# The order of the far tokens' first layer norm in a hybrid decoder step on eight cores

## The chip, the cores and the metric

The kernel runs on one Trainium2 chip, on all of its 8 NeuronCores, each with its own program data and without exchange between them. The metric is the device time of one execution in microseconds, that of the slowest core, as the median of several runs. Lower is better.

## What is computed

One step of a decoder layer for a prompt of 1024 tokens and 8 samples of 4 tokens each. The part that this case is about is the first of its norms, with the feed-forward half-step in front of it and the key projection behind it:

```python
x = layer_norm(ALPHA * x + 0.5 * swiglu_half(x, p['w_ff1_up'], p['w_ff1_down']), p['ln1_g'], p['ln1_b'])
h = jnp.einsum('btd,de->bte', x, p['w_in'])
q, k, v, conv_in, gates = jnp.split(h, SPLIT_POINTS, axis=-1)
...
def layer_norm(x, g, b):
    mu = jnp.mean(xf, axis=-1, keepdims=True)
    var = jnp.mean(jnp.square(xf - mu), axis=-1, keepdims=True)
    y = (xf - mu) * lax.rsqrt(var + LN_EPS) * g + b
```

After it come stick-breaking attention of 16 heads over the keys and values, a convolution branch with a projection `pb` of its own, a mix of both, a second norm, a second feed-forward half-step and a third norm. All of it is in float32, to float32 accuracy.

## The kernel before

**Who does what.** Each core owns 128 prompt tokens and 4 sample tokens, and computes for itself the keys and values of all prompt tokens before its own. These are in two groups: the near ones, kept with the own tokens in a group `a` of 388 columns, and the far ones, a group `b` of TB = 640 columns, which is worked in two halves `c` of CH = 320 columns (`BOTH[c]`). Features lie on the 128 partitions, in KB = 8 blocks `kb`.

**Weights.** They come as tiles of 128 x 1024 float32 (512 KB), in one order (`stream()`) through a ring. Most are split in two parts, a high part in the matmul's fast float32 format, cast by ScalarE (line 457, `highs_to`), and the low rest, by VectorE or GpSimd (line 462, `lows_dve`, `lows_to`). Three landing places `raw` take the tiles; a place is loaded again once the low part of its tile is made, and the load is issued by SyncE in the order of the stream. Activations are split too (`xb[:, 0]` high, `xb[:, 1]` low), and a product is three matmuls: high x high, high weight x low, low weight x high. Tiles of the projection `pb`, among others, are used whole; a float32 matmul with a whole tile, or with the averaging matrix `avg`, leaves two records in the trace.

**The order of the work** is written out by hand, engine by engine, and each engine runs its own list in order; semaphores alone hold them together. `ffa_*` is the first feed-forward half-step of group `a`, `ffb_*` that of group `b` with other work laid between, `gap_*` the stretch of this case, `far_*` the keys, values and attention of the far tokens (the far steps, `STEPS`), `mix_*` and `ff2_*` the rest.

**The gap.** `gap_pe` first runs the last pair of down tiles of group `b` (`down`, line 1506), half 0 and then half 1, block by block; VectorE adds each result to `acc_b` (line 1630). The norm is over features, that is over partitions and blocks. GpSimd adds up the eight blocks of a half (line 1569, into `tmb[:, 2]`), TensorE multiplies the sum by `avg`, which leaves the mean in every partition (`mean(c)`, line 1512, bank 4 for both halves), VectorE subtracts it block by block (`centre`, line 1636), ScalarE squares each block (`squares`, line 1582), TensorE adds the squares up by eight matmuls with `avg` in bank 5 (`var`, line 1519), ScalarE makes 1/sqrt by Ln and Exp (`rstd`, lines 1586 and 1588). Then `finish(c)` on VectorE scales a block (line 1646), ScalarE writes its high part to `xb` (`high_x`, line 1593), VectorE the low part (line 1652), and TensorE runs the two first key tiles over it (`keys`, line 1526; six matmuls for a block of a half). The first step of the far steps, step 0, is line 1702 (key tile 2).

Squares lie in four places in `tmb[:, 0:2]`, taken in turn, so that the square number `n` waits for the matmul that reads number `n - 4`. TensorE's list behind the last down matmul is: the fourth projection tile (`pb_pe(pe, PB_EARLY)`, line 550), four squares of half 0, the mean of half 1, the other four squares, the fifth and the sixth projection tile, then the key blocks of half 0, with two square matmuls of half 1 behind each of the blocks 2 to 5, then the key blocks of half 1:

```python
for kb in range(KB):
    pe.wait_ge(S["b_x1_lo"], kb + 1)
    keys(0, (0, 1), kb)
    if 2 <= kb < 6:
        var(1, (2 * kb - 4, 2 * kb - 3))
```

The mean of half 1 waits in the list until half 0 is centred, since both means use bank 4. The sixth projection tile uses the bank of the fourth, and waits (`pb_wait`) until VectorE has multiplied that result into `sig_b` (`pb_dve`, line 1485). ScalarE casts the weight tiles of the first keys between the squares, VectorE makes their low parts between the centrings.

Of the kernel before, what the change touches and what calls it, by code (L numbers as in the profile page):

```python
# [9 lines left out]
F32 = mybir.dt.float32  # L10
# [278 lines left out]
def build(nc, A, O):  # L289
    with ExitStack() as top:  # L290
        S = {n: top.enter_context(nc.semaphore(n)) for n in SEMS}

        def sb(name, shape, dt=F32, ctx=top):
            return ctx.enter_context(nc.sbuf_tensor(name, shape, dt))
# [47 lines left out]
        with ExitStack() as c:  # L342
            ghb, glb = sb("ghb", [P, 3, TB], F32R, c), sb("glb", [P, 3, TB], F32R, c)
            tmb = sb("tmb", [P, 4, TB], F32, c)
        with ExitStack() as c:
            vb_all = sb("vb_all", [P, FAR, D], F32, c)
            lsq = sb("lsq", [P, KB, NQ], F32, c)
            assert FAR * D + KB * NQ <= GB
# [141 lines left out]
        def tile_ready(pe, n):  # L490
            if not split(n):
                return landed(pe, n)
            sem, count = low_done(n)
            pe.wait_ge(S[sem], count)
# [3 lines left out]
        def highs_to(act, end):  # L498

            for n in range(highs[0], min(end, W_END)):  # L500
                high_act(act, n)
            highs[0] = max(highs[0], end)
# [969 lines left out]
        def pb_pe(pe, t):  # L1472
            if t == 0:
                pe.wait_ge(S["conv_kept"], 1)
            pb_wait(pe, t)
            if t < PB_EARLY:
                pe.wait_ge(S["az_done"], 2 * min(PB_SLOTS[t] - PAIR_SLOT, KB - 1) + 2)
            elif t == PB_EARLY:
                pe.wait_ge(S["a_at"], H)
                pe.wait_ge(S["a_o"], KB)  # L1480
            whole_linear(pe, PLACE["pb", t], pb_bank(t), conv_y)
# [8 lines left out]

        def square_slot(n):

            return tmb[:, n % 4 // 2, BOTH[n % 2]]

        KEYS_BANK = {(0, 0): 0, (0, 1): 1, (1, 0): 2, (1, 1): 3}

        def gap_pe(pe):
            n = PLACE["db", FT - 2]

            def down(c, d):  # L1500
                idx = KB * c + d
                if idx >= 4:
                    pe.wait_ge(S["acc_b"], DONE + idx - 3)
                for k in range(2):
                    for i, (w, x) in enumerate(((high, ghb), (high, glb), (low, ghb))):
                        mm = pe.matmul(ps[:, idx % 4, 0:CH], w(n + k, d * P, (d + 1) * P), x[:, (FT - 2 + k) % 3, BOTH[c]],  # L1506
                                       start=(k == 0 and i == 0), stop=(k == 1 and i == 2))
                mm.then_inc(S["down_out"], 1) if idx < 2 * KB - 1 else mm.then_inc(S["w_used"], 2)

            def mean(c):  # L1510
                pe.wait_ge(S["b_sum"], (KB - 1) * (c + 1))
                pe.matmul(ps[:, 4, 0:CH], avg[:, :], tmb[:, 2, BOTH[c]], start=True, stop=True).then_inc(S["b_mean"], 1)

            def var(c, some):
                if c:
                    pe.wait_ge(S["b_log"], c)
                for kb in some:
                    pe.wait_ge(S["b_sq"], KB * c + kb + 1)
                    pe.matmul(ps[:, 5, 0:CH], avg[:, :], square_slot(KB * c + kb), start=(kb == 0), stop=(kb == KB - 1)) \
                        .then_inc(S["b_sqsum"], 1)  # L1520

            def keys(c, some, kb):
                for m in some:
                    tile = PLACE["kb", m]
                    for k, (w, x) in enumerate(((high, 0), (high, 1), (low, 0))):
                        mm = pe.matmul(ps[:, KEYS_BANK[c, m], 0:CH], w(tile, kb * P, (kb + 1) * P), xb[:, x, kb, BOTH[c]],
                                       start=(kb == 0 and k == 0), stop=(kb == KB - 1 and k == 2))
                    if kb == KB - 1:
                        mm.then_inc(S["kb_out" if c == 0 else "w_used"], 1)

            tile_ready(pe, n)
            tile_ready(pe, n + 1)
            pe.wait_ge(S["prod_lo"], 2 * FT)
            pe.wait_ge(S["silu_done"], 2 * FT)
            pe.wait_ge(S["prod_done"], 2 * FT)
            for c in range(2):
                for d in range(KB):
                    down(c, d)
                    if c and d == 4:
                        pe.wait_ge(S["az_done"], H)  # L1540
                        pe.wait_ge(S["pb_done"], PB_EARLY)
                        mean(0)
            pb_pe(pe, PB_EARLY)
            var(0, range(4))
            pe.wait_ge(S["b_cent"], KB)
            mean(1)
            var(0, range(4, KB))
            pb_pe(pe, PB_EARLY + 1)
            pb_pe(pe, PB_EARLY + 2)
            pe.wait_ge(S["acc_b"], DONE + 2 * KB)  # L1550
            tile_ready(pe, PLACE["kb", 0])
            tile_ready(pe, PLACE["kb", 1])
            for kb in range(KB):
                pe.wait_ge(S["b_x1_lo"], kb + 1)
                keys(0, (0, 1), kb)
                if 2 <= kb < 6:
                    var(1, (2 * kb - 4, 2 * kb - 3))
            for kb in range(KB):
                pe.wait_ge(S["b_x1_lo"], KB + kb + 1)
                keys(1, (0, 1), kb)  # L1560
# [12 lines left out]
        def gap_act(act):  # L1573
            nc.scalar.preload_act_table_set("natural_log_exp_and_others")

            def squares(c, some):
                for kb in some:
                    n = KB * c + kb
                    act.wait_ge(S["b_cent"], n + 1)
                    if n >= 4:  # L1580
                        act.wait_ge(S["b_sqsum"], n - 3)
                    act.activation(square_slot(n), acc_b[:, kb, BOTH[c]], ACT.Square).then_inc(S["b_sq"], 1)

            def rstd(c):
                act.wait_ge(S["b_sqsum"], KB * (c + 1))
                act.activation(tmb[:, 2, BOTH[c]], ps[:, 5, 0:CH], ACT.Ln, bias=eps[:, 0:1]).then_inc(S["b_log"], 1)
                act.wait_ge(S["b_log"], c + 1)
                act.activation(tmb[:, 3, BOTH[c]], tmb[:, 2, BOTH[c]], ACT.Exp, scale=-0.5).then_inc(S["b_rstd"], 1)

            def high_x(c, some):  # L1590
                for kb in some:
                    act.wait_ge(S["b_scaled"], KB * c + kb + 1)
                    act.activation(xb[:, 0, kb, BOTH[c]], acc_b[:, kb, BOTH[c]], ACT.Identity, bias=lnp[:, 1, kb:kb + 1]) \
                        .then_inc(S["b_x1_hi"], 1)

            def keep(c, m):
                if c == 0:
                    act.wait_ge(S["kb_out"], m + 1)
                else:
                    act.wait_ge(S["w_used"], used("kb", m))  # L1600
                act.copy(kb_all[:, m, BOTH[c]], ps[:, KEYS_BANK[c, m], 0:CH]).then_inc(S["kb_kept"], 1)

            highs_to(act, PLACE["pb", PB_EARLY] + 3)
            squares(0, range(4))
            highs_to(act, PLACE["kb", 0] + 1)
            squares(0, range(4, KB))
            highs_to(act, PLACE["kb", 1] + 1)
            rstd(0)
            for kb in range(KB):
                high_x(0, (kb,))  # L1610
                squares(1, (kb,))
                if kb == 3:
                    highs_to(act, PLACE["kb", 1] + 2)
            rstd(1)
            highs_to(act, PLACE["kb", 1] + 3)
            high_x(1, range(KB))
            for m in range(K_FIRST):
                keep(0, m)
            for m in range(K_FIRST):
                keep(1, m)  # L1620

        def gap_dve(dve):
# [10 lines left out]
            def centre(c, kb):  # L1633
                dve.wait_ge(S["b_mean"], c + 1)
                dve.wait_ge(S["acc_b"], DONE + KB * c + kb + 1)
                dve.tensor_tensor(acc_b[:, kb, BOTH[c]], acc_b[:, kb, BOTH[c]], ps[:, 4, 0:CH], ALU.subtract) \
                    .then_inc(S["b_cent"], 1)

            def finish(c):
# [20 lines left out]
                        centre(0, d - 5)  # L1660
            for kb in range(3, KB):
                centre(0, kb)
            pb_dve(dve, PB_EARLY)
            lows_dve(dve, PLACE["kb", 0] + 1)
            for kb in range(4):
                centre(1, kb)
            lows_dve(dve, PLACE["kb", 1] + 1)
            for kb in range(4, KB):
                centre(1, kb)
            finish(0)  # L1670
            pb_dve(dve, PB_EARLY + 1)
            finish(1)
            pb_dve(dve, PB_EARLY + 2)
            lows_dve(dve, PLACE["kb", 1] + 3)
# [575 lines left out]
```

## Time and profile before

| | us |
|---|---|
| median of 3 runs | 1308.43 (lowest 1308.41, highest 1393.58) |
| the profiled execution | 1308.31 |
| span of its slowest core (6), first to last instruction | 1306.5 |
| spans of all eight cores | 1303.3 to 1306.5 |
| TensorE busy | 1287.8 (99% of the span) |
| VectorE, ScalarE, GpSimd busy | 666.5, 486.6, 333.2 |
| granted TensorE clock, mean of each core | 0.997 to 0.999 of full |

All times are of the profile of core 6, from the start of its span. An engine's busy time says how full it is, not whether it is waited for; for that there are TensorE's idle times with their releasers. The end of a matmul's record is modelled and overlaps the next one's start, so durations on TensorE are taken from start to start. On VectorE and ScalarE, too, a following instruction with no wait starts up to 0.1 us ahead of the end of the one before.

### The profile page before, as it was taken

What the parts mean: (1) busy time and instruction counts of PE and PEld (TensorE: products, weight loads), DVE (VectorE), ACT (ScalarE), POOL (GpSimd) and SP (SyncE); (2) the same over time, 40 slices, a digit from 0 to 9 for tenths busy, and PEclk for the clock granted to TensorE, in tenths of its full rate; (3) what the DMA queues carried; (4) which work ended last, traced back from release to release, by engine and by line L of the source; (5) the groups of instructions that cost most, each with busy time, mean ns of one, the idle gap of its engine ahead of it and who ended that gap; (6) DMA issues with size and microseconds to landing.
All of it is one profiled execution on the core that took longest, in us unless ns stands there. A gap on an engine that the chain in (4) does not pass through costs nothing.

```text
span 1306.5 us, 21873 instructions; the slowest of 8 cores (1303.3 to 1306.5 us)
## 1 busy us (share of the span) xinstructions
PE 1287.8 (99%) x9103; PEld 1250.9 (96%) x9103; DVE 666.5 (51%) x1134; ACT 486.6 (37%) x711; POOL 333.2 (26%) x176
## 2 busy tenths in 40 slices
PE   8999999999999999999999999999999999999997
PEld 8999999999999999999999998998998999999997
DVE  4224222223676785767851431468666877325443
ACT  5333442323553352533522322256435555301001
POOL 2655655457102001020034625213140000001000
PEclk8999999999999999999999999999999999999999
DMA  6653344342344342543474424112121212497992
GB/s 196 191 162 122 117 131 129 113 129 65 110 150 131 114 149 80 176 132 114 149 177 145 120 65 145 65 65 65 49 101 63 81 33 66 159 294 233 291 291 88
DMA packets 52345, 171.75 MB, mean 131 GB/s; under 512 B 7956, under 2 KB 10644, under 8 KB 52248
## 3 DMA queue, kind: packets, MB, share of 16 engines
q1 hardware_dynamic: 46448, 158.29, 38.1%
q0 software_dynamic: 2304, 8.39, 2.0%
q10 hardware_dynamic: 3496, 3.69, 1.4%
q8 instruction: 72, 1.18, 0.4%
q14 instruction: 25, 0.20, 0.1%
HBM read 167.92 MB, written 2.42 MB: 130 GB/s over the span
## 4 chain that ended last, share of the span: by engine, by line
PE 94%; DVE 3%; issue 1%; ACT 1%; DMA 0%; DVEq 0%; ACTq 0%
PE ps L524 39%; PE ps L846 11%; PE ps L550 9%; PE ps L651 7%; PE ps L537 4%; PE ps L1711 4%; PE ps L992 3%; PE ps L1702 3%; PE ps L1978 3%; PE ps L539 2%; PE ps L1506 1%; PE ps L630 1%; PE ps L1773 1%; PE ps L1757 1%; PE ps L1228 1%
## 5 line engine op out<-in xcount | busy, mean ns | idle before, releaser
L462 POOL TENSOR_TENSOR wl<-raw,wh 128x1024 fp32r<-128x1024 f32 x117 | 282.6, 2429 | 587.2 <-ACT wh L457 587.0
L457 ACT CAST wh<-raw 128x1024 fp32r<-128x1024 f32 x202 | 208.5, 1046 | 338.4 <-PE ps L524 121.3
L524 PE MATMUL ps<-xb,wh 128*128 128x320 f32 x1408 | 265.9, 311 | 0.0
L524 PEld LDWEIGHTS ps<-xb,wh 128*128 128x128 f32 x1408 | 220.3, 188 | 4.6 <-issue 4.0
L524 PE MATMUL ps<-xa,wh 128*128 128x388 f32 x800 | 207.0, 340 | 0.0
L524 PE MATMUL ps<-xb,wl 128*128 128x320 f32 x704 | 160.5, 309 | 0.0
L524 PEld LDWEIGHTS ps<-xa,wh 128*128 128x128 f32 x800 | 145.3, 188 | 0.0
L524 PE MATMUL ps<-xa,wl 128*128 128x388 f32 x400 | 135.3, 338 | 0.0
L462 DVE TENSOR_TENSOR wl<-raw,wh 128x1024 fp32r<-128x1024 f32 x85 | 103.2, 1223 | 39.6 <-ACT wh L457 39.2
L524 PEld LDWEIGHTS ps<-xb,wl 128*128 128x128 f32 x704 | 117.7, 188 | 0.0
L923 DVE TENSOR_TENSOR acc_b<-acc_b,ps 128x640 f32<-128x640 f32 x80 | 65.6, 821 | 98.1 <-PE ps L846 98.1
L846 PE MATMUL ps<-ghb,wh 128*128 128x320 f32 x320 | 99.5, 311 | 0.5 <-DVE acc_b L923 0.5
L846 PE MATMUL ps<-ghb,wl 128*128 128x320 f32 x320 | 98.9, 309 | 0.0
L846 PE MATMUL ps<-glb,wh 128*128 128x320 f32 x320 | 98.9, 309 | 0.0
L718 DVE SCALAR_TENSOR_TENSOR tma<-tma,ps 128x388 f32<-128x388 f32 x22 | 12.3, 559 | 146.5 <-PE ps L524 141.6
L1077 DVE SCALAR_TENSOR_TENSOR taps<-glu,wdw,taps 128x162 f32<-128x162 f32 x224 | 83.6, 449 | 0.0
L537 PE MATMUL ps<-xa,wh 128*128 128x264 f32 (+1 forms) x320 | 79.3, 338 | 0.0
L524 PEld LDWEIGHTS ps<-xa,wl 128*128 128x128 f32 x400 | 75.1, 188 | 0.0
L539 PE MATMUL ps<-xa,wl 128*128 128x132 f32 (+1 forms) x320 | 73.5, 230 | 0.0
L904 DVE SCALAR_TENSOR_TENSOR tmb<-tmb,ps 128x640 f32<-128x640 f32 x22 | 18.1, 821 | 92.5 <-PE ps L524 92.4
L699 DVE TENSOR_TENSOR acc_a<-acc_a,ps 128x388 f32<-128x388 f32 x88 | 48.2, 557 | 31.4 <-PE ps L651 31.4
L846 PEld LDWEIGHTS ps<-ghb,wh 128*128 128x128 f32 x320 | 60.1, 188 | 2.0 <-issue 1.0
(263 smaller groups left out, 2327.3 us busy)
## 6 DMA issues: line engine op xcount, KB each, us to landing
raw<-in_w_tiles SPq DMA_DIRECT2D x226, 512.0 KB, 4.3
w_ring<-in_w_tiles SPq DMA_DIRECT2D x66, 512.0 KB, 5.5
acc_b<-in_xb_t SPq DMA_DIRECT2D x8, 320.0 KB, 4.3
raw<-in_w_tiles SPq DMA_DIRECT2D x4, 256.0 KB, 7.6
acc_a<-in_xa_t ACTq DMA_DIRECT2D x4, 194.0 KB, 7.7
acc_a<-in_xa_t SPq DMA_DIRECT2D x4, 194.0 KB, 9.9
x_scratch<-cy ACTq DMA_DIRECT2D x1, 528.0 KB, 2.7
out_k_t<-ka ACTq DMA_DIRECT2D x1, 528.0 KB
```

What stands on the lines that cost most here:

```text
L457: act.copy(high(n), place(PLACE_OF[n])).then_inc(S["w_high"], 1)
L462: eng.tensor_tensor(low(n), place(PLACE_OF[n]), high(n).bitcast(F32), ALU.subtract) \
L524: mm = pe.matmul(out, w(n, kb * P, (kb + 1) * P), x[:, part, kb, cols], start=(kb == 0 and k == 0), stop=(kb == KB - 1 and k == 2))
L537: pe.matmul(out.rearrange("p (h n) -> p h n", h=2), high(n, kb * P, (kb + 1) * P), both, start=(kb == 0), stop=False, skip_group_check=True)
L539: mm = pe.matmul(out[:, 0:width], low(n, kb * P, (kb + 1) * P), both[:, 0, :], start=False, stop=(kb == KB - 1), skip_group_check=True)
L550: mm = pe.matmul(ps[:, bank, 0:NQ], whole(n, kb * P, (kb + 1) * P), x[:, kb, :], start=(kb == 0), stop=(kb == KB - 1), skip_group_check=True)
L651: mm = pe.matmul(ps[:, 4 + d % 4, 0:TA], w(n + k, d * P, (d + 1) * P), x[:, 2 * (g % 2) + k, :], start=(k == 0 and i == 0), stop=(k == 1 a ...
L699: dve.tensor_tensor(acc_a[:, d, :], acc_a[:, d, :], ps[:, 4 + d % 4, 0:TA], ALU.add) \
L846: mm = pe.matmul(ps[:, 2 * (d % 2) + c, 0:CH], w(n + k, d * P, (d + 1) * P), x[:, (2 * g + k) % 3, BOTH[c]], start=(k == 0 and i == 0), st ...
L923: dve.tensor_tensor(duo(acc_b[:, d, :]), duo(acc_b[:, d, :]), pset(d % 2), ALU.add) \
L1077: dve.scalar_tensor_tensor(out=dst, in0=src, scalar=wdw[:, i, j:j + 1], in1=dst, op0=ALU.mult, op1=ALU.add).then_inc(S["tap_done"], 1)
L1711: mm = pe.matmul(ps[:, bank, 0:2 * P], xb[:, x, kb, part * P:(part + 1) * P], w(tile, off, off + 2 * P), start=(kb == 0 and k == 0), stop= ...
```

## The change

Five edits, all in the gap. (1) The squares of half 1 get eight places of their own, a new tile `sqb`, which lies over the hidden tiles `ghb` and `glb` of the feed-forward half-step; only half 0 still waits for its four places. (2) The mean of half 1 goes to bank 0. (3) On TensorE the variance of half 0 stands ahead of the fourth projection tile, with the mean of half 1 behind its third square, and the variance of half 1 stands as a whole behind the sixth projection tile, ahead of all keys. (4) On ScalarE the eight squares of half 0 stand together, ahead of the casts of both key tiles; three squares of half 1 stand ahead of the first high part and the others one behind each of the next; the cast of the tile of step 0 stands behind `rstd(1)`, with that of the next tile. (5) On VectorE the centrings of half 1 stand together behind those of half 0, then both low parts of key tiles, then the projection's product; the low part of the tile of step 0 stands ahead of `finish(1)` instead of behind it. GpSimd's and SyncE's lists stay as they are.

```diff
@@ -342,6 +342,8 @@
+        with ExitStack() as c:
+            sqb = sb("sqb", [P, KB, CH], F32, c)
@@ -1490,7 +1492,9 @@
         def square_slot(n):
 
-            return tmb[:, n % 4 // 2, BOTH[n % 2]]
+            return tmb[:, n % 4 // 2, BOTH[n % 2]] if n < KB else sqb[:, n - KB, :]
+
+        MEAN_BANK = (4, 0)
...
@@ -1509,7 +1513,8 @@
             def mean(c):
                 pe.wait_ge(S["b_sum"], (KB - 1) * (c + 1))
-                pe.matmul(ps[:, 4, 0:CH], avg[:, :], tmb[:, 2, BOTH[c]], start=True, stop=True).then_inc(S["b_mean"], 1)
+                pe.matmul(ps[:, MEAN_BANK[c], 0:CH], avg[:, :], tmb[:, 2, BOTH[c]], start=True, stop=True) \
+                    .then_inc(S["b_mean"], 1)
@@ -1540,21 +1545,20 @@
+            var(0, range(3))
+            mean(1)
+            var(0, range(3, KB))
             pb_pe(pe, PB_EARLY)
-            var(0, range(4))
-            pe.wait_ge(S["b_cent"], KB)
-            mean(1)
-            var(0, range(4, KB))
             pb_pe(pe, PB_EARLY + 1)
             pb_pe(pe, PB_EARLY + 2)
             pe.wait_ge(S["acc_b"], DONE + 2 * KB)
+            pe.wait_ge(S["b_cent"], 2 * KB)
+            var(1, range(KB))
             tile_ready(pe, PLACE["kb", 0])
             tile_ready(pe, PLACE["kb", 1])
             for kb in range(KB):
                 pe.wait_ge(S["b_x1_lo"], kb + 1)
                 keys(0, (0, 1), kb)
-                if 2 <= kb < 6:
-                    var(1, (2 * kb - 4, 2 * kb - 3))
@@ -1577,7 +1581,7 @@
                     act.wait_ge(S["b_cent"], n + 1)
-                    if n >= 4:
+                    if 4 <= n < KB:
                         act.wait_ge(S["b_sqsum"], n - 3)
@@ -1601,16 +1605,14 @@
             highs_to(act, PLACE["pb", PB_EARLY] + 3)
-            squares(0, range(4))
-            highs_to(act, PLACE["kb", 0] + 1)
-            squares(0, range(4, KB))
+            squares(0, range(KB))
             highs_to(act, PLACE["kb", 1] + 1)
             rstd(0)
+            squares(1, range(3))
             for kb in range(KB):
                 high_x(0, (kb,))
-                squares(1, (kb,))
-                if kb == 3:
-                    highs_to(act, PLACE["kb", 1] + 2)
+                if kb + 3 < KB:
+                    squares(1, (kb + 3,))
             rstd(1)
             highs_to(act, PLACE["kb", 1] + 3)
             high_x(1, range(KB))
@@ -1660,15 +1662,13 @@
             for kb in range(3, KB):
                 centre(0, kb)
-            pb_dve(dve, PB_EARLY)
-            lows_dve(dve, PLACE["kb", 0] + 1)
-            for kb in range(4):
+            for kb in range(KB):
                 centre(1, kb)
             lows_dve(dve, PLACE["kb", 1] + 1)
-            for kb in range(4, KB):
-                centre(1, kb)
+            pb_dve(dve, PB_EARLY)
             finish(0)
             pb_dve(dve, PB_EARLY + 1)
+            lows_dve(dve, PLACE["kb", 1] + 2)
             finish(1)
             pb_dve(dve, PB_EARLY + 2)
             lows_dve(dve, PLACE["kb", 1] + 3)
```

TensorE, from the last down matmul to the first key matmul, before:

```order
L1506 MATMUL ps<-ghb,wl 128x320
L550 MATMUL ps<-conv_y,w_ring 128x132 x8
L1519 MATMUL ps<-tmb,avg 128x320 x4
L1512 MATMUL ps<-tmb,avg 128x320
L1519 MATMUL ps<-tmb,avg 128x320 x4
L550 MATMUL ps<-conv_y,w_ring 128x132 x16
L1526 MATMUL ps<-xb,wh 128x320 x2
```

and now (`sqb` holds half 1's squares; in the new file line 1506 is 1510, 550 is 552, 1512 is 1516, 1519 is 1524, 1526 is 1531):

```order
L1510 MATMUL ps<-ghb,wl 128x320
L1524 MATMUL ps<-tmb,avg 128x320 x3
L1516 MATMUL ps<-tmb,avg 128x320
L1524 MATMUL ps<-tmb,avg 128x320 x5
L552 MATMUL ps<-conv_y,w_ring 128x132 x24
L1524 MATMUL ps<-sqb,avg 128x320 x8
L1531 MATMUL ps<-xb,wh 128x320 x2
```

All eight squares of half 0 and the mean of half 1 have moved ahead of the projection tiles, which now stand together, and all eight of half 1 stand ahead of the first key matmul.

VectorE, from the centrings behind the last addition to the first scalings, before (1636 centres, 1485 is the projection's product, 462 a weight tile's low part, 1646 scales):

```order
L1636 TENSOR_TENSOR acc_b<-acc_b,ps 128x320 x6
L1485 TENSOR_TENSOR sig_b<-sig_b,ps 128x132
L462 TENSOR_TENSOR wl<-raw,wh 128x1024
L1636 TENSOR_TENSOR acc_b<-acc_b,ps 128x320 x4
L462 TENSOR_TENSOR wl<-raw,wh 128x1024
L1636 TENSOR_TENSOR acc_b<-acc_b,ps 128x320 x4
L1646 SCALAR_TENSOR_TENSOR acc_b<-acc_b,lnp,tmb 128x320 x2
```

and now (1638 centres, 1487, 464, 1648):

```order
L1632 TENSOR_TENSOR acc_b<-acc_b,ps 128x320
L1638 TENSOR_TENSOR acc_b<-acc_b,ps 128x320 x14
L464 TENSOR_TENSOR wl<-raw,wh 128x1024 x2
L1487 TENSOR_TENSOR sig_b<-sig_b,ps 128x132
L1648 SCALAR_TENSOR_TENSOR acc_b<-acc_b,lnp,tmb 128x320 x2
L1654 SCALAR_TENSOR_TENSOR xb<-acc_b,lnp,xb 128x320
```

Fourteen centrings stand in a row, the last six of half 0 and the eight of half 1, where six and twice four stood with other work between, and the projection's product has moved from ahead of the low parts to behind them.

VectorE again, from the last low parts of half 0 to the first ones of half 1 (1646 or 1648 scales, 1652 or 1654 makes a low part of `xb`), before:

```order
L1646 SCALAR_TENSOR_TENSOR acc_b<-acc_b,lnp,tmb 128x320
L1652 SCALAR_TENSOR_TENSOR xb<-acc_b,lnp,xb 128x320 x2
L1485 TENSOR_TENSOR sig_b<-sig_b,ps 128x132
L1646 SCALAR_TENSOR_TENSOR acc_b<-acc_b,lnp,tmb 128x320 x2
L1652 SCALAR_TENSOR_TENSOR xb<-acc_b,lnp,xb 128x320
```

and now:

```order
L1648 SCALAR_TENSOR_TENSOR acc_b<-acc_b,lnp,tmb 128x320
L1654 SCALAR_TENSOR_TENSOR xb<-acc_b,lnp,xb 128x320 x2
L1487 TENSOR_TENSOR sig_b<-sig_b,ps 128x132
L464 TENSOR_TENSOR wl<-raw,wh 128x1024
L1648 SCALAR_TENSOR_TENSOR acc_b<-acc_b,lnp,tmb 128x320 x2
L1654 SCALAR_TENSOR_TENSOR xb<-acc_b,lnp,xb 128x320
```

A weight tile's low part, that of step 0, has moved in between the product and the scaling of half 1; before, it stood behind all of half 1, with that of the next tile.

## Rows read from the trace of the kernel before

**Rows 1.** The page: its first line and TensorE's busy time, share, instructions.
```profile
span 1306.5 us, 21873 instructions; the slowest of 8 cores (1303.3 to 1306.5 us)
...
PE 1287.8 (99%) x9103; PEld 1250.9 (96%) x9103; DVE 666.5 (51%) x1134; ACT 486.6 (37%) x711; POOL 333.2 (26%) x176
```

**Rows 2.** TensorE's waits: line, waited for; us in total, times, longest.
```profile
PE ps L630 <- DVE xa L707: 3.8, 1, 3.8
...
PE ps L1711 <- ACT vb_all L1731: 1.1, 2, 0.8
```

**Rows 3.** TensorE's timeline in the gap: start, us, engine, line, ..., count [idle before].
```profile
973.84 1.96 PE L550 MATMUL ps<-conv_y,w_ring 128*128 128x132 f32 x16
975.64 2.32 PE L1519 MATMUL ps<-tmb,avg 128*128 128x320 f32 x8
977.79 0.70 PE L1512 MATMUL ps<-tmb,avg 128*128 128x320 f32 x2
...
980.49 3.76 PE L550 MATMUL ps<-conv_y,w_ring 128*128 128x132 f32 x32
984.80 0.54 PE L1526 MATMUL ps<-xb,wh 128*128 128x320 f32 x2 [0.55 <-DVE xb L1652]
...
987.54 1.24 PE L1519 MATMUL ps<-tmb,avg 128*128 128x320 f32 x4
...
989.50 1.24 PE L1519 MATMUL ps<-tmb,avg 128*128 128x320 f32 x4
...
996.09 0.31 PE L1526 MATMUL ps<-xb,wl 128*128 128x320 f32 x1
997.82 0.56 PE L1526 MATMUL ps<-xb,wh 128*128 128x320 f32 x2 [1.42 <-DVE xb L1652]
...
1005.59 0.53 PE L1702 MATMUL ps<-xb,wh 128*128 128x320 f32 x2 [0.19 <-DVE wl L462]
```

**Rows 4.** ScalarE's timeline, 957 to 1020 us.
```profile
973.20 0.47 ACT L1582 ACTIVATE tmb<-acc_b 128x320 f32<-128x320 f32 x1 [15.44 <-DVE acc_b L1636]
974.09 0.47 ACT L1582 ACTIVATE tmb<-acc_b 128x320 f32<-128x320 f32 x1 [0.41 <-DVE acc_b L1636]
974.96 0.87 ACT L1582 ACTIVATE tmb<-acc_b 128x320 f32<-128x320 f32 x2 [0.40 <-DVE acc_b L1636]
975.74 1.03 ACT L457 CAST wh<-raw 128x1024 fp32r<-128x1024 f32 x1
976.67 1.85 ACT L1582 ACTIVATE tmb<-acc_b 128x320 f32<-128x320 f32 x4
```

**Rows 5.** VectorE's timeline, 957 to 1020 us.
```profile
976.84 0.29 DVE L1485 TENSOR_TENSOR sig_b<-sig_b,ps 128x132 f32<-128x132 f32 x1
...
980.13 1.22 DVE L462 TENSOR_TENSOR wl<-raw,wh 128x1024 fp32r<-128x1024 f32 x1
981.27 1.68 DVE L1636 TENSOR_TENSOR acc_b<-acc_b,ps 128x320 f32<-128x320 f32 x4
982.86 1.01 DVE L1646 SCALAR_TENSOR_TENSOR acc_b<-acc_b,lnp,tmb 128x320 f32<-128x320 f32 x2
...
995.75 1.01 DVE L1646 SCALAR_TENSOR_TENSOR acc_b<-acc_b,lnp,tmb 128x320 f32<-128x320 f32 x2 [3.67 <-ACT tmb L1588]
997.21 0.55 DVE L1652 SCALAR_TENSOR_TENSOR xb<-acc_b,lnp,xb 128x320 fp32r<-128x320 f32 x1 [0.45 <-ACT xb L1593]
...
1003.55 0.56 DVE L1652 SCALAR_TENSOR_TENSOR xb<-acc_b,lnp,xb 128x320 fp32r<-128x320 f32 x1 [0.24 <-ACT xb L1593]
```

**Rows 6.** GpSimd's timeline, 957 to 1020 us.
```profile
969.82 5.95 POOL L1569 TENSOR_TENSOR tmb<-tmb,acc_b 128x320 f32<-128x320 f32 x6
```

**Rows 7.** Three stretches: us, busy by engine, TensorE's granted clock, DMA share, GB/s.
```profile
8.00:14.00 6.00, 5.19 (x16) 5.06 (x17) 3.86 (x8) 3.48 (x8) 0.00 (x0) 0.50 0.94 277
984.80:997.82 13.02, 11.60 (x64) 10.04 (x65) 7.87 (x18) 9.45 (x20) 0.00 (x0) 1.00 0.00 0
1005.60:1140.00 134.40, 133.30 (x1091) 125.59 (x1092) 86.74 (x102) 68.05 (x109) 0.00 (x0) 1.00 0.25 82
```

More of the change, by code:

```diff
@@ L1635, in centre @@
                 dve.wait_ge(S["acc_b"], DONE + KB * c + kb + 1)
-                dve.tensor_tensor(acc_b[:, kb, BOTH[c]], acc_b[:, kb, BOTH[c]], ps[:, 4, 0:CH], ALU.subtract) \
+                dve.tensor_tensor(acc_b[:, kb, BOTH[c]], acc_b[:, kb, BOTH[c]], ps[:, MEAN_BANK[c], 0:CH], ALU.subtract) \
                     .then_inc(S["b_cent"], 1)
```

## The prediction

> **What bounds the kernel now.** I read the page first: TensorE is busy 1287.8 us of a span of 1306.5 [rows 1]. Only the 18.7 us in which it stands still can be saved without less work, and the change takes none of its matmuls away. The list of its waits and its timeline say where some of them are. The reader is to see two stops in the gap (the stretch between the last down matmuls and the far tokens' steps), 0.55 us at 984.80 and 1.42 at 997.82, both at line 1526, the keys, which wait for low parts of `xb` by VectorE (line 1652), and 1.1 us in a later stage at line 1711 [rows 2, 3]. Then I read ScalarE, VectorE and GpSimd in the gap. Both halves of the norm run through one chain: centred columns (VectorE, 1636), squares (ScalarE, 1582), variance (TensorE, 1519), Ln and Exp (ScalarE, 1586 and 1588), then scale, high and low part (1646, 1593, 1652). At the second stop it is the second half's variance that is late: its squares' matmuls lie between the first half's key blocks, and VectorE, which waits 3.67 us for Exp, starts to scale at 995.75 [rows 5].
>
> **Prices on TensorE, from starts.** Four square matmuls (8 records) take 975.64 to 977.79, so 0.54 us each, and the mean matmul has the same shape; a projection tile takes 973.84 to 975.64, 1.80; from one pair of squares to the next (987.54 to 989.50) it is 1.96, less two squares 0.88 for the key block of one `kb` [rows 3]. After 973.84 there are 16 squares, one mean, three projection tiles and 16 key blocks, before and after: 8.64 + 0.54 + 5.40 + 14.08 = 28.66 us. With no stop step 0 (line 1702) would start at 1002.50; it starts at 1005.59. So the gap loses 3.09 us, more than the two waits: the recorded idle time leaves out the refill of the pipeline, and the second half's keys are fed slowly, as their low parts start at 997.21 and so on to 1003.55, seven steps of 0.91 [rows 3, 5].
>
> **Part 1, first variance ahead of the projection tiles, second mean inside it.** Three square matmuls now stand where the first projection tile stood. Their squares end at 973.20 + 0.47 = 973.67, at 974.56 and at 975.43 [rows 4]. Behind VectorE's last write TensorE started 0.06 us later (997.21 + 0.55 to 997.82) [rows 3, 5]; I take 0.10. The three start at 973.84, 974.66 and 975.53 where they could have followed each other at 0.54: TensorE loses 0.28 + 0.33 = 0.61 us, which the projection tile has hidden until now. This is the price of the change. The second mean can start at 976.07; GpSimd's sum ends at 969.82 + 5.95 = 975.77 [rows 6]. The bounds of its term: before, this matmul started at 977.79 with no wait, so the sum was there by then, whatever a GpSimd record is worth; the extra loss is between 0 and 1.72 us. I take 0, by the record. The mean has its own bank, so it waits for none of the first half's centrings. Five more squares follow from 976.61; ScalarE has theirs ready by 977.6 (the fifth behind 975.83, 1.85 for four [rows 4]), so TensorE is the slower one, and the first variance is over at 979.31.
>
> **Part 2, VectorE: eight centrings in a row, two low parts of weights, then the projection product.** The mean is out at 976.07 + 0.70 = 976.77, VectorE is free at 976.84. Eight centrings at 0.40 (981.27 to 982.86 for four), two low parts at 1.14 (980.13 to 981.27) and the product (0.29, less the overlap of 0.08 that the low part has too, 0.20) [rows 3, 5] give 976.84 + 3.20 + 2.28 + 0.20 = 982.52 for the first scaling, against 982.86. Ln and Exp do not bound it: Ln can start at 979.5 and Exp is over by 980.6. The two casts that the low parts need now stand behind eight squares: 977.6 + 2 x 1.03 = 979.7 [rows 4]; the first low part comes at 980.04, cover 0.3. The third projection tile waits for that product, since it takes its bank: product done near 982.6, tile due at 979.31 + 3.60 = 982.91, cover 0.3 again. Both are thin; each microsecond that VectorE is later costs one from there.
>
> **Part 3, second variance ahead of the keys, with places of its own.** The projection tiles end at 984.71, eight square matmuls follow until 989.03, then the first half's keys. Three of the squares now run right behind Exp, as the own places let them wait for no matmul; the other five stand one behind each of the first five high parts. VectorE scales and lowers a block in 0.91: the first high part starts near 983.1, the fifth near 986.8, the eighth square ends at 987.7, and TensorE wants it at 984.71 + 7 x 0.54 = 988.49. Cover 0.8. The first stop goes: the first low part is there at 984.3 and wanted at 989.03, the eighth near 990.6 and wanted at 995.2. These keys end at 996.07.
>
> **Part 4, the second half's chain starts earlier.** Its variance is over at 989.2. ScalarE comes to Ln behind its eighth high part, at 989.9, is through Exp at 990.9, and has cast the next weight tile at 991.9; VectorE makes that tile's low part (1.14) ahead of the second scaling, which so starts at 993.05, against 995.75. The first low part then ends 2.01 later, as before (995.75 to 997.21 + 0.55) [rows 5], at 995.06, wanted at 996.07: cover 1.0. The eighth follows 6.34 later, 1001.4, wanted at 1002.23: cover 0.8. The second stop goes, and so does the slow feeding. The weight tile's low part, the last thing for which step 0 waited (0.19) [rows 3], is done long ahead; only that of the tile for step 2 is left behind the second scaling. No DMA is added. The load into the freed place is issued about 12 us earlier, where the queues moved 0 GB/s [rows 7].
>
> **The sum.** 973.84 + 28.66 + 0.61 = 1003.11, and 0.05 for the change of line: 1003.16 against 1005.59, 2.43 us. The same by stops: 984.80 less 980.49 + 3.60 is 0.71, 997.82 less 996.24 (996.09 and the 0.15 of a last matmul) is 1.58, and 1005.59 less 997.82 + 7.04 is 0.73; these go, 0.61 comes, 2.41 [rows 3]. What follows hangs on TensorE's first scores on every engine, so I let all of it move as one, its 1.1 us of waits too. The profiled execution took 1308.31 us, 1.8 more than its span; the median of the runs is 1308.43, 0.12 above it. 1308.43 - 2.4 = 1306.0.
>
> **A rule weighed.** From 8 to 14 us TensorE was granted 0.50 of its clock, the lower level of 1.2 GHz, behind a wait of 3.8 us at line 630; around the 1.42 us stop it kept 1.00, 2.4 GHz [rows 2, 3, 7]. The Trainium skill, "TensorE: Matmul & The Clock Gate", section "HAM oscillation — how this bites in real kernels", says that a long enough pause between matmuls takes the clock back to half, and so speaks against any order that makes TensorE wait. By that rule the new waits in front (0.28 and 0.33) would have to be far longer than reckoned; the trace's stop of 1.42 us bears out the harmless side.
>
> **The rivals.**
> - The second mean comes late because GpSimd's sum does: up to 1.72 us, so up to 1307.7. For it: 0.3 us of cover, by a rough record. Against: nothing but that. 0.08.
> - The second variance is a wall: the eighth square, behind five high parts, comes after 988.49, or the third projection tile waits for a late product. Each costs one for one; with 1 us it is 1307.0. Against: a cast and the waits for slots that stood among these squares are gone. 0.04.
> - The gain is given back in the far steps: if their ScalarE and VectorE chain sets the end, the waits at 1711 grow by what was won, 1308.4. For it: 1.1 us of them exist. Against: of 134.4 us TensorE is busy 133.3 there and VectorE 86.7 [rows 2, 7]. 0.07.
> - More is won: the weights that come earlier take the 1.1 us away too, 1304.9. 0.05.
> - The other side, slower: the waits in front grow into a pause that halves the clock. A stretch of 6 us at 0.50, as long as the first one [rows 7], does 3 us of work and loses 3.0, over the gain: 1308.43 - 2.4 + 3.0 = 1309.0. It decides from the point where the pause is clearly longer than the 1.42 us that did no harm. 0.03.
>
> **How the numbers follow.** Forecast 0.73, the rivals as given. The range 1305.0 to 1307.8 takes in the wall and the late mean above, and most of the higher gain below; the far steps and the clock are outside. About 2% (26 us) is what a measurement of this kernel can tell from no change, and no case comes near it: within 2% 0.98, faster 0.01, slower 0.01.
>
> **What would show it.** No wait at the key matmuls of either half; two short waits (0.2 to 0.35) at the second and third square; from the start behind the last down matmul (973.84 now) to step 0 it takes 29.3 us instead of 31.75; the second half's scaling starts 2.7 us earlier counted from there; clock 1.00 throughout. I am wrong if the second mean or the third projection tile waits, if the waits at 1711 grow, or if those 31.75 us shrink by less than 1.5.

## The result and the profile after

The changed kernel takes 1306.18 us (median of 20 runs) against 1308.47 (20 runs): a ratio of 0.9982, with a 95% interval of 0.9976 to 0.9988. That is 2.3 us faster, and clear of no change, though far inside 2%. The prediction was 1306.0. Lone runs of either kernel far above these (1344 to 1416 us; in the one of 1416 four cores had 0.86 to 0.88 of the clock) are disturbed ones, which the ratio leaves out.

In the profile after, the span of the slowest core (5) is 1304.2 us. TensorE's timeline behind the last down matmul, and the first rows of step 0:

```profile
974.37 2.45 PE L1524 MATMUL ps<-tmb,avg 128*128 128x320 f32 x6
976.66 0.70 PE L1516 MATMUL ps<-tmb,avg 128*128 128x320 f32 x2
977.20 2.85 PE L1524 MATMUL ps<-tmb,avg 128*128 128x320 f32 x10
979.89 5.56 PE L552 MATMUL ps<-conv_y,w_ring 128*128 128x132 f32 x48
985.29 4.47 PE L1524 MATMUL ps<-sqb,avg 128*128 128x320 f32 x16
989.36 0.70 PE L1531 MATMUL ps<-xb,wh 128*128 128x320 f32 x2
...
1003.53 0.31 PE L1531 MATMUL ps<-xb,wl 128*128 128x320 f32 x1
1003.67 0.46 PE L1702 MATMUL ps<-xb,wh 128*128 128x320 f32 x2
```

The reader is to see that no row has an idle time: both stops of [rows 3] are gone, and so is the wait at step 0. From the start behind the last down matmul to step 0 it takes 1003.67 - 974.37 = 29.30 us. Before it took 31.75 [rows 3]. I call this stretch the gap from here on. It took 29.29 to 29.31 on each of the eight cores, and 31.74 or 31.75 on each before. The two new waits of the front are in the rows of the weight loads, since each matmul's load waits first:

```profile
974.26 0.31 PEld L1524 LDWEIGHTS ps<-tmb,avg 128*128 128x128 f32 x2
975.13 0.30 PEld L1524 LDWEIGHTS ps<-tmb,avg 128*128 128x128 f32 x2 [0.57 <-ACT tmb L1586]
976.01 0.30 PEld L1524 LDWEIGHTS ps<-tmb,avg 128*128 128x128 f32 x2 [0.58 <-ACT tmb L1586]
976.39 0.46 PEld L1516 LDWEIGHTS ps<-tmb,avg 128*128 128x128 f32 x2
```

The matmuls behind these two loads start at 975.14 and 976.02, 0.77 and 1.65 us into the gap, where 0.54 and 1.08 would be the pace without waits: 0.23 and 0.34 us late. The mean starts at 2.29 (976.66), 0.64 behind the third square instead of 0.54. Three squares at the pace would take 1.62 together: the front lost 0.67 us.

VectorE's timeline, which answers to [rows 5]:

```profile
974.98 5.69 DVE L1638 TENSOR_TENSOR acc_b<-acc_b,ps 128x320 f32<-128x320 f32 x14
980.59 2.35 DVE L464 TENSOR_TENSOR wl<-raw,wh 128x1024 fp32r<-128x1024 f32 x2
982.86 0.29 DVE L1487 TENSOR_TENSOR sig_b<-sig_b,ps 128x132 f32<-128x132 f32 x1
983.06 1.01 DVE L1648 SCALAR_TENSOR_TENSOR acc_b<-acc_b,lnp,tmb 128x320 f32<-128x320 f32 x2
...
992.43 1.23 DVE L464 TENSOR_TENSOR wl<-raw,wh 128x1024 fp32r<-128x1024 f32 x1 [1.03 <-ACT wh L459]
993.57 1.01 DVE L1648 SCALAR_TENSOR_TENSOR acc_b<-acc_b,lnp,tmb 128x320 f32<-128x320 f32 x2
```

Fourteen centrings, two low parts and the product follow each other with no idle time; the first scaling starts 8.69 us into the gap, that of the second half at 993.57, 19.20 in, where it was 21.91 in before [rows 3, 5]. The low part of step 0's tile stands between, behind a wait of 1.03 us for its cast. ScalarE's timeline (compare [rows 4]):

```profile
978.00 0.47 ACT L1586 ACTIVATE tmb<-acc_b 128x320 f32<-128x320 f32 x1 [0.44 <-PE ps L1524]
978.37 1.97 ACT L459 CAST wh<-raw 128x1024 fp32r<-128x1024 f32 x2
...
987.67 0.45 ACT L1586 ACTIVATE sqb<-acc_b 128x320 f32<-128x320 f32 x1
...
990.45 0.51 ACT L1590 ACTIVATE tmb<-ps,eps 128x320 f32<-128x320 f32 x1
```

The eighth square of the first half waits 0.44 us for its place, which the prediction does not have. The eighth of the second half ends at 988.12; its matmul was wanted at 985.29 + 7 x 0.54 = 989.07. The Ln of the second half starts at 990.45, 16.08 into the gap (16.06 in the sum).

The waits of TensorE from 950 us to the end are those of before without the gap's, the far steps' 1.1 us [rows 2] among them:

```profile
PE ps L1711 <- ACT vb_all L1731: 1.1, 2, 0.9
PE ps L1369 <- ACT at_a L1402: 0.6, 1, 0.6
PE ps L579 <- ACT lsq L599: 0.3, 1, 0.3
PE ps L1995 <- ACT lsq L2007: 0.2, 1, 0.2
```

The granted clock in the gap stayed at full:

```profile
974.37:1003.67 29.30, 29.16 (x180) 25.77 (x179) 26.79 (x55) 21.09 (x42) 1.73 (x2) 1.00 0.17 55
```

### The profile page after: what moved, and what is told of

Same layout as the page of the kernel before. It is cut to its first block, busy times and chain, and to the rows that moved or that the text cites. A ratio compares the mean times of both kernels' runs of the same rounds, so it can differ in the third digit from the quotient of the medians.

```text
span 1304.2 us, 21861 instructions; the slowest of 8 cores (1301.5 to 1304.2 us)
## 1 busy us (share of the span) xinstructions
PE 1290.1 (99%) x9103; PEld 1252.8 (96%) x9103; DVE 665.9 (51%) x1134; ACT 486.8 (37%) x711; POOL 333.0 (26%) x176
## 4 chain that ended last, share of the span: by engine, by line
PE 95%; DVE 2%; issue 1%; ACT 1%; DMA 0%; DVEq 0%; SPq 0%; ACTq 0%
PE ps L526 39%; PE ps L848 11%; PE ps L552 10%; PE ps L653 7%; PE ps L539 4%; PE ps L1711 4%; PE ps L994 3%; PE ps L1702 3%; PE ps L1978 3%; PE ps L541 2%; PE ps L1531 1%; PE ps L1510 1%; PE ps L632 1%; PE ps L1773 1%; PE ps L1757 1%
```

## The experiments

Each edit is of the changed kernel. The gap and the time from step 0 to the end are those of each profile's slowest core. Each ratio is to runs of the kernel before that were made with it.

| run | gap | step 0 to end | median | ratio to before, 95% interval |
|---|---|---|---|---|
| before | 31.75 | 300.91 | 1308.47 | |
| the change | 29.30 | 300.53 | 1306.18 | 0.9982 (0.9976 to 0.9988) |
| e1 front hidden | 28.64 | 300.56 | 1305.22 | 0.9977 (0.9966 to 0.9987) |
| e2 second variance among keys | 34.42 | 300.78 | 1310.97 | 1.0020 (1.0011 to 1.0029) |
| e3 front alone | 31.60 | 300.64 | 1308.27 | 0.9998 (0.9988 to 1.0008) |
| e4 low part late | 29.30 | 300.51 | 1305.75 | 0.9980 (0.9971 to 0.9989) |
| e5 four places | 29.64 | 300.55 | 1306.27 | 0.9981 (0.9971 to 0.9991) |
| e6 one mean bank | 30.25 | 300.62 | | |
| e7 VectorE late | 30.37 | 300.97 | 1307.82 | 0.9995 (0.9985 to 1.0006) |
| e8 mean late, 2 | 30.78 | 300.57 | 1307.43 | 0.9994 (0.9984 to 1.0005) |
| e9 mean late, 6 | 35.92 | 300.57 | 1313.54 | 1.0038 (1.0023 to 1.0053) |
| e10, e1 again | 28.65 | 300.57 | | |

e6 and e10 have too few runs for a ratio. Medians and gaps differ by up to 0.9 us in what they say, as the gap itself starts between 973.6 and 975.6 us on these cores; below one microsecond I go by the gap. But for e2 and e9, the gap of all eight cores of a profile agrees within 0.03 us.

**e1_hide_front: the price of the front, and a better order.**

```diff
-            var(0, range(3))
-            mean(1)
-            var(0, range(3, KB))
             pb_pe(pe, PB_EARLY)
+            var(0, range(1))
+            mean(1)
+            var(0, range(1, KB))
...
             for kb in range(3, KB):
                 centre(0, kb)
+            pb_dve(dve, PB_EARLY)
             for kb in range(KB):
                 centre(1, kb)
             lows_dve(dve, PLACE["kb", 1] + 1)
-            pb_dve(dve, PB_EARLY)
             finish(0)
```

> The changed kernel with the fourth projection tile again ahead of the first variance (first square, second mean, seven squares behind it), and VectorE's projection product again ahead of the second half's centrings. The gap is counted from the start that follows the last down matmul to step 0: 31.75 us before, 29.30 with the change, 28.66 of pure matmul work. My theory says that the 0.6 us that the change pays stand at the second and third square and are hidden by the projection tile: gap 28.7 to 28.9, no stop on TensorE, some 0.5 us faster than the change (near 1305.7). The eighth square of the second half has only 0.2 us of cover here, the second half's first low part 0.5. The rival, that the thin covers give out once the front is tighter: a wait at the second variance or at the second half's keys, and a gap of 29.3 or more.

TensorE's timeline of this kernel:

```profile
974.00 1.96 PE L552 MATMUL ps<-conv_y,w_ring 128*128 128x132 f32 x16
975.80 0.70 PE L1524 MATMUL ps<-tmb,avg 128*128 128x320 f32 x2
976.34 0.70 PE L1516 MATMUL ps<-tmb,avg 128*128 128x320 f32 x2
976.88 3.93 PE L1524 MATMUL ps<-tmb,avg 128*128 128x320 f32 x14
980.64 3.76 PE L552 MATMUL ps<-conv_y,w_ring 128*128 128x132 f32 x32
984.24 4.47 PE L1524 MATMUL ps<-sqb,avg 128*128 128x320 f32 x16
...
1002.64 0.46 PE L1702 MATMUL ps<-xb,wh 128*128 128x320 f32 x2
```

The gap is 28.64 us, the 28.66 of pure matmul work, with no wait in it. So the front's price was real and is 0.66 us (29.30 less 28.64), and the projection tile hides it. The thin covers held. The median is 1.0 us under that of the change; the intervals of the two ratios overlap, so it is the gap that shows the step. This is the best version of all. A second profile of the same kernel was to show how well such a gap repeats.

> The kernel of e1_hide_front once more, for a second profile: the gap should again be 28.6 to 28.7, with no wait of TensorE in it, and the time from step 0 to the end 300.5 to 301.0 as in all kernels so far.

It gave 28.65 and 300.57.

**e2_var1_among_keys and e3_front_alone: where the gain is.**

```diff
-            var(1, range(KB))
...
                 keys(0, (0, 1), kb)
+                if 2 <= kb < 6:
+                    var(1, (2 * kb - 4, 2 * kb - 3))
```

> The changed kernel with the second variance's matmuls back among the first half's key blocks (two behind each of the blocks 2 to 5), all else as in the change. My theory: the variance is over 9.6 us later, and now the cast and the low part of step 0's weight tile stand between Exp and the first scaling too, so the second stop comes back longer than before: scaling starts 23.9 us into the gap, first low part at 25.7, gap 33.2, 3.9 us more than the change and 1.4 more than before, near 1310.0. The rival, that the gain comes from the front and from the separate places: the gap stays under 30.5.

The front and the places are not what carries the gain. The pause came as reckoned (key matmuls go on 25.68 us into the gap), but the gap was 34.42, 1.2 over the 33.2. Three stretches of the slowest core (2) show the rest (us, busy by engine, clock, DMA share, GB/s), and below them stand the key row behind the pause, the first row of step 0 and the stretch between, all of core 6:

```profile
999.20:1000.40 1.20, 1.11 (x7) 1.07 (x8) 1.20 (x4) 0.56 (x1) 0.00 (x0) 1.00 0.91 372
1000.40:1003.90 3.50, 3.50 (x15) 3.50 (x14) 3.38 (x8) 2.15 (x4) 0.00 (x0) 0.51 0.02 8
1003.90:1008.00 4.10, 4.10 (x29) 4.10 (x29) 2.98 (x6) 1.52 (x5) 0.00 (x0) 1.00 0.03 6
```

```profile
999.97 0.56 PE L1531 MATMUL ps<-xb,wh 128*128 128x320 f32 x2 [3.27 <-DVE xb L1655]
...
1007.61 0.46 PE L1703 MATMUL ps<-xb,wh 128*128 128x320 f32 x2
```

```profile
999.97:1007.61 7.64, 7.64 (x49) 7.19 (x49) 7.27 (x15) 4.26 (x9) 0.00 (x0) 1.00 0.14 57
```

Core 2, behind a pause of 3.27 us, ran at 0.51 of the clock, the level of 1.2 GHz, from 1000.4 to 1003.9. Core 6 had the same pause of 3.27 us in the same execution, kept 1.00, and its gap was 1007.61 - 974.30 = 33.31, near the 33.2 of the expectation. So all but 0.1 of the miss is the clock, which seven of the eight cores lost (mean 0.89 from 994 to 1010 us on each) and one kept.

e3 has the edit of e2 and puts the cast and the low part of step 0's tile back:

```diff
                 if kb + 3 < KB:
                     squares(1, (kb + 3,))
+                if kb == 3:
+                    highs_to(act, PLACE["kb", 1] + 2)
...
-            lows_dve(dve, PLACE["kb", 1] + 2)
             finish(1)
```

> As the last one, and the cast and low part of step 0's weight tile back where they stood before the change: so only the front, the second mean's bank and the separate places are left of the change. My theory: the front wins 0.7 at the first stop and pays 0.6, the second stop (1.4) and the slow feeding come back: gap 31.6, time as before the change, 1308.3. The rival, that the front and the places carry the gain: gap 30 or less, time near 1306.5.

```profile
997.89 0.56 PE L1531 MATMUL ps<-xb,wh 128*128 128x320 f32 x2 [1.42 <-DVE xb L1657]
...
1005.66 0.53 PE L1704 MATMUL ps<-xb,wh 128*128 128x320 f32 x2 [0.19 <-DVE wl L464]
```

The gap is 31.60, with the second stop of 1.42 us and the 0.19 at step 0 just as in [rows 3]. The front by itself is worth 0.15 us: it wins the first stop and pays for it at the squares. The other 2.3 us go with the three things that e3 takes back together: the second variance's place ahead of the keys, and the cast and the low part of step 0's tile. In e2 the variance's place alone was taken back, and even the core at full clock needed 33.31 us, so without that place there is no gain. The low part is taken alone in e4; the cast alone was not tried.

**e4_low_late: does step 0's low part have to move?** The last edit of e3's diff alone:

```diff
-            lows_dve(dve, PLACE["kb", 1] + 2)
             finish(1)
```

> The changed kernel with the low part of step 0's weight tile made behind the second scaling again; its cast stays. My theory: it is then over 1 us ahead of step 0, since the second half ends earlier, and nothing waits: gap 29.3, same time as the change. The rival, that moving it away was a part of the gain: step 0 waits for it, gap 29.6 or more.

The gap is 29.30 as with the change. The move is worth nothing once the second half is early; in e2 it stands in the pause and is a loss.

**e5_four_places and e6_one_mean_bank: the places and the bank.**

```diff
-            return tmb[:, n % 4 // 2, BOTH[n % 2]] if n < KB else sqb[:, n - KB, :]
+            return tmb[:, n % 4 // 2, BOTH[n % 2]]
...
-                    if 4 <= n < KB:
+                    if n >= 4:
```

> The changed kernel with the second half's squares in the four old places, so each waits for the matmul that read the place. My theory: the fifth to eighth square each wait for a matmul of the second variance that starts only behind the projection tiles, the high and low parts behind them come up to 1 us later, the eighth square slips by about the 0.8 us of cover and a little more: gap 29.5 to 29.7, 0.2 to 0.4 more than the change. The rival, that the own places carry the change: over 1 us more.

```profile
985.72 0.47 ACT L1586 ACTIVATE tmb<-acc_b 128x320 f32<-128x320 f32 x1 [1.08 <-PE ps L1524]
...
988.26 0.45 ACT L1586 ACTIVATE tmb<-acc_b 128x320 f32<-128x320 f32 x1
```

The fifth square waited 1.08 us for its place, and the eighth ended at 988.71, where TensorE wanted it near 988.7:

```profile
984.81 3.53 PEld L1524 LDWEIGHTS ps<-tmb,avg 128*128 128x128 f32 x14
988.77 0.30 PEld L1524 LDWEIGHTS ps<-tmb,avg 128*128 128x128 f32 x2 [0.42 <-ACT tmb L1586]
```

Its weight load waited 0.42 us, and the first key matmul started 15.16 us into the gap (989.17 from 974.01) instead of 14.99, 0.17 later. The second half's chain is later too, and two of its last low parts end only when their keys are due (one runs from 1000.26 for 0.55 us, and its first key matmul starts at 1000.86). These keys add the other 0.17 us, though TensorE's rows show no idle time there. Together 0.34 us came through into the gap. The own places are worth that, no more.

```diff
-        MEAN_BANK = (4, 0)
+        MEAN_BANK = (4, 4)
...
             var(0, range(3))
+            pe.wait_ge(S["b_cent"], KB)
             mean(1)
```

> The changed kernel with both means in bank 4, so that TensorE waits at the second mean until the first half is centred. My theory: the last centring ends 3.1 us into the gap and the mean, due 2.3 in, starts at 3.2: 0.9 us lost one for one, gap 30.2, VectorE equally later. The rival, that the rest has room: less than 0.4 more than the change.

```profile
978.76 0.81 PE L1516 MATMUL ps<-tmb,avg 128*128 128x320 f32 x2 [0.68 <-DVE acc_b L1639]
```

The gap is 30.25, 0.95 more, with this wait at the mean, which starts 3.13 us into the gap (from 975.63) instead of 2.29. That is 0.84; another 0.10 is that the square behind it starts 0.64 us later (at 979.40) and not 0.54, as behind the stop in front in the changed kernel. The bank of its own is worth almost three times what the places are.

**e7_vector_late and e8_mean_late_2: the thin covers.** e7 makes one low part twice ahead of the product:

```diff
+            lows_dve(dve, PLACE["kb", 0] + 1)
+            n = PLACE["kb", 1]
+            dve.wait_ge(S["w_high"], FIRST + SPLIT.index(n) + 1)
+            dve.tensor_tensor(low(n), place(PLACE_OF[n]), high(n).bitcast(F32), ALU.subtract) \
+                .then_inc(S["extra"], 1)
+            dve.wait_ge(S["extra"], 1)
             lows_dve(dve, PLACE["kb", 1] + 1)
```

e8 puts two additions into a free place ahead of GpSimd's last one:

```diff
+                    if c and kb == KB - 1:
+                        for i in range(2):
+                            pool.tensor_tensor(tmb[:, 3, BOTH[1]], acc_b[:, 0, BOTH[1]], acc_b[:, 1, BOTH[1]], ALU.add) \
+                                .then_inc(S["extra"], 1)
+                            pool.wait_ge(S["extra"], i + 1)
```

> The changed kernel with one low part of a weight tile made twice on VectorE (1.2 us more) ahead of the projection's product. My theory: the sixth projection tile waits for that product; of 1.2 us some 0.3 are cover, so 0.9 comes through, gap 30.2, and nothing more behind it, since everything else shifts with TensorE. The rival, that VectorE's queue has no cover anywhere or is needed again at the keys: 1.2 or more; that the tile does not wait for it: under 0.4.

> The changed kernel with two more additions on GpSimd ahead of the last one of the second sum (about 2 us), to set the price of a late second mean. My theory: a late mean costs one for one, as VectorE and TensorE both hang on it; of 2.0 us 0.4 are cover, so 1.6 more, gap 30.9, clock 1.00. The rival, that the first variance can wait in cover: under 0.8 more.

```profile
984.75 2.07 PE L552 MATMUL ps<-conv_y,w_ring 128*128 128x132 f32 x16 [0.81 <-DVE sig_b L1487]
```

e7's sixth projection tile waited 0.81 us for the product, and the gap grew by 1.07, somewhat more than the 0.9 of the sum. In e8 the mean started 3.66 us into the gap instead of 2.29, 1.37 later, and the gap grew by 1.48. Both come through one for one once the cover is used up, and each stop costs 0.10 us on top: the instruction behind it takes 1.90 from start to start in e7 (984.75 to 986.65) instead of 1.80, and 0.64 in e8 instead of 0.54. In e7 one thing more was missed: "nothing more behind it" does not hold. From step 0 to the end it took 300.80 to 301.16 us on the eight cores, where the changed kernel took 300.44 to 300.71, and TensorE's waits of the far steps (line 1711 there, 1717 here) were 1.4 us instead of 1.1. Why is open.

**e9_mean_late_6: e8's edit with `range(6)`, to see the clock.**

> The changed kernel with six more additions on GpSimd ahead of the last one of the second sum: a pause of some 5 us on TensorE in the first variance, longer than any stop in the gap of the kernel before. The run with the second variance among the keys had a pause of 3.3 us, and behind it key matmuls 0.27 us apart instead of 0.15 for some 3.3 us; it was 1.2 us slower than the waits alone make it. My theory now: a pause of that size brings TensorE's clock down to half. Here then: the pause (5.2 us more than the change, reckoned from 1.5 us for two additions) and on top of it about 1.5 to 3 us of matmuls at half the clock, gap 36 to 37.7, granted clock 0.50 in some microseconds behind the pause. The rival, that the loss in that run was something else than a pause: gap 34.5 with clock 1.00.

```profile
982.39 1.44 PE L1516 MATMUL ps<-tmb,avg 128*128 128x320 f32 x2 [4.93 <-POOL tmb L1578]
983.62 3.69 PE L1524 MATMUL ps<-tmb,avg 128*128 128x320 f32 x10
```

```profile
982.39:983.62 1.23, 1.23 (x2) 0.84 (x3) 0.00 (x0) 0.00 (x0) 0.00 (x0) 0.50 0.00 0
983.62:985.50 1.88, 1.88 (x5) 1.24 (x4) 1.64 (x5) 0.51 (x2) 0.00 (x0) 0.56 0.00 0
985.50:990.00 4.50, 4.50 (x33) 3.99 (x32) 4.50 (x10) 3.92 (x7) 0.00 (x0) 1.00 0.10 36
```

These rows are of the slowest core (3). Its mean starts 7.38 us into the gap, 5.09 later than with the change, and the gap grew by 6.62: the other 1.53 us are the clock (with the 0.10 of any stop), at 0.50 behind the pause of 4.93 us and back at 1.00 by 985.5. All eight cores had the dip, and core 3 lost least by it: it is the slowest since its gap starts last, at 975.01. On the other seven the gap was 36.75 to 37.55 us, and the same difference is 2.35 to 3.12. So the clock's share spans the 1.5 to 3 us that I expected.

## Why the prediction came out right

- **The bound.** What stands still on TensorE was the whole of it: the gap shrank by 2.45 us (2.43 in the sum; 2.44 or 2.45 core by core), and the time from step 0 to the end was 300.91 and is 300.53 on the slowest cores, 300.58 and 300.53 as the medians of eight. Over all the runs it lies between 300.51 and 300.97 on the slowest core, while the gap moved by 7 us. With the change the far steps moved as one block, with their 1.1 us of waits; neither the rival that gives the gain back nor the one that wins more happened.
- **Part 1.** The price of the front was 0.67 us (0.61 in the sum); e1 shows it as 0.66. The two late starts were 0.23 + 0.34 = 0.57, and the sum lacked the 0.10 by which the pace is late behind a stop. It had 0.05 too much instead, "for the change of line", for which no row stood: without stops the gap is 28.64 (e1), not above the 28.66 of pure work. That 29.32 and 29.30 agree so closely is in part that these two cancel. The mean did not wait for GpSimd (rival 1), and e8 shows what it would have cost.
- **Part 2.** The first scaling stood at 8.68 us into the gap in the sum and at 8.69 in the profile, the first variance ended at 5.47 and 5.52. The cover of the sixth projection tile was 0.34 (0.3 in the sum). Missed here: ScalarE's eighth square waits for its place, since the mean now stands ahead of the fourth square's matmul. It cost nothing: the two casts behind it are done at 980.34, 0.25 us before the first low part starts, and that low part needs only the first of them. So the 0.3 of cover that the prediction gives it, counted from both casts, is too small.
- **Part 3.** The eighth square ended 13.75 us into the gap (13.9 in the sum), 0.95 ahead of need: the wall (rival 2) did not bind. e2 and e3 show that the gain stands and falls with this part, and not with the front.
- **Part 4.** The second half's scaling started at 19.20 into the gap, 19.21 in the sum. But I counted the low part of step 0's tile as a part of the change's order without saying whether it is needed; e4 shows that it is not.
- **The clock.** It stayed at 1.00 with the two stops in front, as reckoned. e2 and e9 show that the rival's mechanism exists in this kernel: behind pauses of 3.27 and 4.93 us it cost 1.1 and 1.5 to 3.1 us, where the rival had 3.0. The change's new order with the variance left among the keys (e2) falls into it; the kernel before, whose pause is 1.42 us, does not.
- **What would show it.** I named two short waits, 0.2 to 0.35 us, at the squares. As late starts they were 0.23 and 0.34. TensorE's own list has none; they stand in the rows of the weight loads alone, as 0.57 and 0.58, since a load is over sooner than its matmul and its idle time starts earlier. Going by that list the front would have seemed free.

## What to carry to other kernels

Where one engine is busy 99% of the time, lay out its instructions by their starts and add up the pure work of a stretch: the rest is what an order can win, and it was 3.09 us here where the list of waits showed 2.2 (0.55, 1.42 and 0.19). Then, for each chain, ask when its last link can be done, not where its work fits in nicely: squares laid between the key blocks looked well hidden, and made the next half late. A filler tile belongs where the chain is not ready yet, in front of it.

## What the runs showed that I had not expected

The same pause of 3.27 us in one execution halved TensorE's clock on seven cores and left it at 1.00 on the eighth; pauses of 1.42 us (before, e3) and 1.22 us (e8) did on none of the eight, one of 4.93 us did on all eight. The loss was 1.1 us (34.42 against 33.31), and 1.53 to 3.12 us behind the longer one. The Trainium skill's "TensorE: Matmul & The Clock Gate" (section "What's actually happening") says that the window over which the chip watches TensorE runs freely and does not start anew with a kernel. By that rule cores that reach the same pause at different moments may come out differently, and these did: the core that was spared in e2 (6) and the one that lost least in e9 (3) are those whose gap starts last, 974.30 and 975.01 us into their spans. That this is the cause was not tried.
